# A hybrid decoder layer on 8 cores: order of the gate work, an earlier split of the first weights, and squares summed on VectorE

**Profiler page.** How to read it: one execution, slowest core, us unless ns; L and a number is a source line. 1 busy time by engine, 2 the same in 40 slices (tenths; PEclk the granted TensorE clock), 3 DMA queues, 4 the chain that set the end, 5 groups by cost and what they waited for, 6 DMA issues and landing times.

```text
span 479.3 us, 7895 instructions; the slowest of 8 cores (472.0 to 479.3 us)
## 1 busy us (share of the span) xinstructions
PE 455.7 (95%) x3202; PEld 431.7 (90%) x3202; DVE 290.7 (61%) x532; ACT 207.2 (43%) x348; POOL 95.9 (20%) x55
## 2 busy tenths in 40 slices
PE   7799999999999999999999999999999989996983
PEld 7697679999999999999999999989989989995982
DVE  3323444523772656856775765767766957898386
ACT  4446721421124232212223112258687667766532
POOL 0443400010401111011011020402252150334000
PEclk9899999999999999999999999999999999997998
DMA  8999889660962731121121120024523223061511
GB/s 230 314 313 327 283 240 274 200 178 10 256 212 53 211 90 45 44 89 45 44 90 44 45 89 1 0 31 157 148 89 142 61 84 142 18 237 66 174 46 48
DMA packets 18331, 61.94 MB, mean 129 GB/s; under 512 B 2552, under 2 KB 4216, under 8 KB 17784
## 3 DMA queue, kind: packets, MB, share of 16 engines
q1 hardware_dynamic: 18296, 61.44, 42.4%
HBM read 57.68 MB, written 3.76 MB: 128 GB/s over the span
## 4 chain that ended last, share of the span: by engine, by line
PE 75%; DMA 7%; DVE 7%; ACT 5%; issue 2%; POOL 1%; SPq 1%; DVEq 0%; ACTq 0%
PE bank L542 16%; PE bank L559 16%; PE bank L544 15%; PE bank L543 15%; DMA wraw<-in_w_stream 7%; PE bank L809 3%; DVE cy L1131 2%; DVE r_tva L1507 1%; POOL wlo L522 1%; PE bank L799 1%; PE bank L647 1%; PE bank L826 1%; ACT cy_h L1029 1%; DVE r_tva L1504 1%; PE bank L665 1%
## 5 line engine op out<-in xcount | busy, mean ns | idle before, releaser
L542 PE MATMUL bank<-xs,whi 128*128 128x344 f32 (+1 forms) x432 | 140.7, 326 | 2.5 <-ACT xpad L886 2.4
L543 PE MATMUL bank<-xs,whi 128*128 128x344 f32 (+1 forms) x432 | 137.7, 319 | 0.0
L544 PE MATMUL bank<-xs,wlo 128*128 128x344 f32 (+1 forms) x432 | 137.5, 318 | 0.0
L522 POOL TENSOR_TENSOR wlo<-wraw,whi 128x1024 fp32r<-128x1024 f32 x26 | 67.5, 2595 | 238.4 <-ACT whi L867 238.4
L542 PEld LDWEIGHTS bank<-xs,whi 128*128 128x128 f32 x432 | 81.2, 188 | 4.8 <-ACT xpad L886 3.6
L544 PEld LDWEIGHTS bank<-xs,wlo 128*128 128x128 f32 x432 | 81.2, 188 | 0.0
L543 PEld LDWEIGHTS bank<-xs,whi 128*128 128x128 f32 x432 | 81.2, 188 | 0.0
L1131 DVE SCALAR_TENSOR_TENSOR cy<-xpad,par,cy 128x1031 f32<-128x1031 f32 (+2 forms) x60 | 77.2, 1287 | 2.1
L559 PE MATMUL bank<-x_own,wraw 128*128 128x132 f32 (+1 forms) x544 | 66.5, 278 | 0.0
L559 PEld LDWEIGHTS bank<-x_own,wraw 128*128 128x128 f32 x544 | 63.7, 190 | 2.3 <-issue 2.0
L867 ACT ACTIVATE whi<-wraw 128x1024 fp32r<-128x1024 f32 (+1 forms) x34 | 35.3, 1042 | 20.6 <-DMA wraw<-in_w_stream 17.4
(11 more groups left out here) (297 smaller groups left out, 741.6 us busy)
## 6 DMA issues: line engine op xcount, KB each, us to landing
wraw<-in_w_stream SPq DMA_DIRECT2D x92, 512.0 KB, 6.0
x_raw<-in_xT SPq DMA_DIRECT2D x8, 514.0 KB, 9.2
m_raw<-in_memT SPq DMA_DIRECT2D x2, 512.0 KB, 6.0
ck<-in_cache_k SPq DMA_DIRECT2D x1, 1024.0 KB, 10.9
cv<-in_cache_v SPq DMA_DIRECT2D x1, 1024.0 KB, 8.0
w_rg<-in_w_rg SPq DMA_DIRECT2D x8, 128.0 KB, 3.8
out_mem_v<-vm SPq DMA_DIRECT2D x1, 1024.0 KB, 11.2
out_mem_kT<-kT SPq DMA_DIRECT2D x1, 1024.0 KB, 9.3
```

Of the source, the lines that this page charges most:

```text
L522: nc.gpsimd.tensor_tensor(wlo[:, n % SLOTS, :], wraw[:, n % SLOTS, :], whi[:, hi_slot(n), :].bitcast(F32), ALU.subtract).then_inc(lo_pool, 1)
L542: mm(out, lh, rh, start=first, stop=False, skip_group_check=skip)
L543: mm(out, lh, rl, start=False, stop=False, skip_group_check=skip)
L544: return mm(out, ll, rh, start=False, stop=last, skip_group_check=skip)
```

**Timings so far.**

- median of 3 runs: 481.11 us (480.17 to 482.05)
- the profiled execution, its own time: 481.54 us
- span of the slowest core; of all cores: 479.3 us; 472.0 to 479.3 us
- TensorE, VectorE, ScalarE, GpSimd busy: 455.7, 290.7, 207.2, 95.9 us
- mean of one remainder of 128x1024, GpSimd (L522); VectorE (L1107): 2595 ns; 1401 ns
- share of DMA in 0-12, 12-24, 24-36, 36-48, 48-60 us: 0.83, 0.98, 0.98, 1.00, 0.87
- granted TensorE clock in 14.6-18 and in 439.7-445.5 us: 0.51; 0.56

**Reference program.**

```python
proj = xf @ w_in                                   # all branches
rg_u = causal_conv(rg_x); a = exp(-8 r softplus(-lam)); h = scan(a, sqrt(1 - a*a) * (i * rg_u))
rg_out = h * silu(rg_gate)                         # r, i: sigmoid of block products of rg_u
s_y = ssd(...) * silu(ssd_z)
s_y = s_y * rsqrt(mean(s_y * s_y, over each of 2 groups of 512 channels) + 1e-5)
xa_out = softmax(q @ mem_k) @ mem_v * silu(xa_gate)
mix = concat(rg_out, s_y * norm_g, xa_out) @ w_out
y = layer_norm(2 ** 0.25 * x + mix)
```

**Patch.**

- The first split units are made one entry earlier (three high parts before K 0, a fourth before K 1), and the units of K and V change hands: VectorE makes the remainders of unit 0 and of the odd units, GpSimd of the even ones.
- In the recurrence tiles ScalarE's and GpSimd's gate operand (GH) comes behind the entry `middle`, where ScalarE copies the first third of the projection.
- In the last tile G 7 goes behind GU 6 and GHB 7, and FA 6 goes ahead of GS 7.
- The squares for the RMS mean: VectorE adds the four tiles of a group (YQ), and TensorE multiplies the sum by the mean matrix once; RMS 0 moves from t = 4 to t = 6.
- The channel mean before the LayerNorm: ScalarE copies three banks, VectorE adds them in three halving steps, `r_sum` gets a product of its own, and the mean is made ahead of output tile 5 instead of 3.

```diff
--- before.py
+++ after.py
@@ -119,14 +119,14 @@
         s += [("SQ", t - 1)] if t else []
-        s += [("BC", t + 1)] if t < 3 else [("RMS", 0)] if t == 4 else [("G", 0)] if t == 7 else []
-        s += [("CV", 3 + t) if t < NT - 1 else ("RCV", 0)]
+        s += [("BC", t + 1)] if t < 3 else [("RMS", 0)] if t == 6 else [("G", 0)] if t == 7 else []
+        s += [("CV", 3 + t) if t < NT - 1 else ("RCV", 0)] + ([("YQ", t - 1)] if t else [])
     first, middle, end, copy = thirds("R", 1)
     s += [first, ("ST", 7), middle, ("GH", 0), ("ZS", 7), ("GS", 0), end, ("STS", 1), ("YO", 7), copy, ("GT", 0), ("GU", 0), ("GV", 0),
-          ("SQ", 7), ("G", 1), ("RCV", 1), ("RMS", 1), ("FA", 0)]
+          ("SQ", 7), ("G", 1), ("RCV", 1), ("YQ", 7), ("RMS", 1), ("FA", 0)]
     for i in range(2, NT - 1):
         first, middle, end, copy = thirds("R", i)
-        s += [first, ("GS", i - 1), ("GH", i - 1), middle, ("FB", i - 2), ("FD", i - 2), end, copy, ("RCV", i), ("GT", i - 1), ("G", i),
+        s += [first, ("GS", i - 1), middle, ("GH", i - 1), ("FB", i - 2), ("FD", i - 2), end, copy, ("RCV", i), ("GT", i - 1), ("G", i),
               ("GU", i - 1), ("GV", i - 1)] + ([("OS", 0)] if i == 2 else []) + [("FA", i - 1), ("OR", i - 2)]
     first, middle, end, copy = thirds("R", 7)
-    s += [first, ("GS", 6), ("GH", 6), middle, ("RCA", 7), ("FB", 5), end, ("RCB", 7), copy, ("RCC", 7), ("FD", 5), ("GT", 6), ("GHA", 7),
-          ("G", 7), ("GU", 6), ("GHB", 7), ("GV", 6), ("GHC", 7), ("GS", 7), ("FA", 6), ("OX", 6), ("OX", 7), ("OR", 5), ("GT", 7),
+    s += [first, ("GS", 6), middle, ("GH", 6), ("RCA", 7), ("FB", 5), end, ("RCB", 7), copy, ("RCC", 7), ("FD", 5), ("GT", 6), ("GHA", 7),
+          ("GU", 6), ("GHB", 7), ("G", 7), ("GV", 6), ("GHC", 7), ("FA", 6), ("GS", 7), ("OX", 6), ("OX", 7), ("OR", 5), ("GT", 7),
           ("GU", 7), ("GV", 7), ("OS", 1), ("FA", 7), ("OS", 2), ("FB", 6), ("FD", 6), ("OS", 3), ("FB", 7), ("FD", 7), ("OS", 4),
@@ -196,3 +196,3 @@
 SPLIT = [n for n in range(UNITS) if ORDER[n][0] in ("K", "V", "P", "R")]
-LO_BY_DVE = [n for n in SPLIT if n < 2 * NT and n % 2 == 0]
+LO_BY_DVE = [n for n in SPLIT if n == 0 or n < 2 * NT and n % 2]
 GATES = [s for s in SCHEDULE if s[0] in ("Z", "G")]
@@ -330,2 +330,3 @@
         o_sq = yt
+        y_sq = d_n[:, 0:OT], d_e[:, 0:OT]
         x_flat = x_raw[:].rearrange("p k a t -> p k (a t)")
@@ -334,3 +335,3 @@
         w_copy, w_mean, w_sum = x_flat[:, 3, 0:UNIT], x_flat[:, 3, UNIT:UNIT + P], x_flat[:, 3, UNIT + P:UNIT + P + 1]
-        r_sum, three, total = x_flat[:, 4, 0:OT], x_flat[:, 4, OT:4 * OT], x_flat[:, 4, 4 * OT:5 * OT]
+        r_sum, partial = x_flat[:, 4, 0:OT], x_flat[:, 5, 0:NT * OT]
 
@@ -362,3 +363,3 @@
         seg_done, seg_exp, m_done = sem("seg_done"), sem("seg_exp"), sem("m_done")
-        y_done, sq_done = sem("y_done"), sem("sq_done")
+        y_done, sq_done, sq_summed = sem("y_done"), sem("sq_done"), sem("sq_summed")
         rg_par_dve, rg_par_act, rg_der = sem("rg_par_dve"), sem("rg_par_act"), sem("rg_der")
@@ -369,3 +370,3 @@
         r_summed, w_mean_set = sem("r_summed"), sem("w_mean_set")
-        bank_copied, banks_summed, total_set = sem("bank_copied"), sem("banks_summed"), sem("total_set")
+        bank_copied, total_set = sem("bank_copied"), sem("total_set")
         ln_std, ln_norm = sem("ln_std"), sem("ln_norm")
@@ -574,4 +575,6 @@
                 mm(o[:, 0:OT], w_mean, mix[:, LAST % 2, :], start=True, stop=False)
+                pe.wait_ge(r_summed, 1)
+                mm(o[:, 0:OT], mean_w[:], r_sum, start=False, stop=False)
                 pe.wait_ge(total_set, 1)
-                give(mm(o[:, 0:OT], mean_w[:], total, start=False, stop=True), "SUM", 0, 0)
+                give(mm(o[:, 0:OT], mean_w[:], partial[:, 0:OT], start=False, stop=True), "SUM", 0, 0)
 
@@ -727,6 +730,6 @@
                     pe.wait_ge(mix_done, 3 + i)
-                    if i == LAST:
-                        pe.wait_ge(banks_summed, 1)
                     for ob in range(NT):
-                        if i == LAST and ob == 3:
+                        if i == LAST and ob % 3 == 0:
+                            pe.wait_ge(bank_copied, ob // 3 + 1)
+                        if i == LAST and ob == 5:
                             channel_mean()
@@ -830,6 +833,4 @@
                     o = take("RMS", i, 0)
-                    for t in range(4 * i, 4 * i + 4):
-                        pe.wait_ge(sq_done, t + 1)
-                        last = mm(o[:, 0:OT], mean_w[:], EA[:, t, :], start=t == 4 * i, stop=t == 4 * i + 3)
-                    give(last, "RMS", i, 0)
+                    pe.wait_ge(sq_summed, 3 * i + 3)
+                    give(mm(o[:, 0:OT], mean_w[:], y_sq[i], start=True, stop=True), "RMS", i, 0)
                 elif kind in GATE_PARTS:
@@ -900,3 +901,3 @@
                 if n is not None:
-                    hi_units(min(n + 2, SPLITS) if n < 2 else split_due(n))
+                    hi_units(SPLITS + n if n < 2 else split_due(n))
                     if NT <= n < 2 * NT:
@@ -1008,3 +1009,3 @@
                     act.wait_ge(y_done, i + 1)
-                    fn(EA[:, i, :], yt[:, i, :], ACT.Square).then_inc(sq_done, 1)
+                    fn(y_sq[i // 4] if i % 4 == 0 else EA[:, i, :], yt[:, i, :], ACT.Square).then_inc(sq_done, 1)
                 elif kind == "RMS":
@@ -1037,3 +1038,3 @@
                     if i == 1:
-                        act.wait_ge(*filled("RMS", 1, 0))
+                        act.wait_ge(sq_summed, 6)
                     c0, c1 = GATE_THIRDS[GATE_PARTS[kind]]
@@ -1073,4 +1074,5 @@
                     fn(w_mean, ones[:], ACT.Copy, scale=w_sum).then_inc(w_mean_set, 1)
-                    act.wait_ge(out_step, out_number("OR", LAST - 1))
-                    fn(three, bank[:, 1, 0:3 * OT], ACT.Copy).then_inc(bank_copied, 1)
+                    for bk, (t0, t1) in enumerate(OUT_TILES):
+                        act.wait_ge(out_step, out_number(*(("OS", LAST) if bk == 2 else ("OR", LAST - 1))))
+                        fn(partial[:, t0 * OT:t1 * OT], bank[:, bk, 0:(t1 - t0) * OT], ACT.Copy).then_inc(bank_copied, 1)
                 elif kind == "LN":
@@ -1152,3 +1154,3 @@
                 if n is not None:
-                    lo_units(min(n + 2, SPLITS) if n < 2 else split_due(n))
+                    lo_units(SPLITS + n if n < 2 else split_due(n))
                 if kind == "K":
@@ -1476,2 +1478,8 @@
                     stt(y, y, 0.5, gate[:, i % 2, :], ALU.mult, ALU.mult).then_inc(y_done, 1)
+                elif kind == "YQ" and i % 4:
+
+                    dve.wait_ge(sq_done, i + 1)
+                    if i > 1:
+                        dve.wait_ge(sq_summed, i // 4 * 3 + i % 4 - 1)
+                    tt(y_sq[i // 4], y_sq[i // 4], EA[:, i, :], ALU.add).then_inc(sq_summed, 1)
                 elif kind == "RMS":
@@ -1518,12 +1526,6 @@
 
-                    dve.wait_ge(bank_copied, 1)
-                    tt(three, three, bank[:, 0, 0:3 * OT], ALU.add).then_inc(banks_summed, 1)
-                    dve.wait_ge(banks_summed, 1)
-                    step(tt(total, three[:, 0:OT], three[:, OT:2 * OT], ALU.add))
-                    step(tt(total, total, three[:, 2 * OT:3 * OT], ALU.add))
-                    dve.wait_ge(r_summed, 1)
-                    step(tt(total, total, r_sum, ALU.add))
-                    dve.wait_ge(out_step, out_number("OS", LAST))
-                    step(tt(total, total, bank[:, 2, 0:OT], ALU.add))
-                    tt(total, total, bank[:, 2, OT:2 * OT], ALU.add).then_inc(total_set, 1)
+                    dve.wait_ge(bank_copied, 3)
+                    for w in (4 * OT, 2 * OT):
+                        step(tt(partial[:, 0:w], partial[:, 0:w], partial[:, w:2 * w], ALU.add))
+                    tt(partial[:, 0:OT], partial[:, 0:OT], partial[:, OT:2 * OT], ALU.add).then_inc(total_set, 1)
                 elif kind == "LN":
```

**Estimate beforehand.** TensorE was taken to bound the kernel, 455.7 of 479.3 us busy. Terms of 7.0 + 2.5 + 1.7 + 1.3 + 0.4 = 12.9 us took 481.1 to about 468.2; the prediction was 468.5 us, range 464.5 to 474.5.

**After the run.** Faster: a run takes 1.5% less time than it did.

The changed kernel took 473.35 us (median of four runs, 473.14 to 474.37), beside 480.64 us for the kernel before (four runs, 480.17 to 482.05). The ratio is 0.9848 with a 95% interval of [0.9821, 0.9874]: 7.3 us faster, where the sum of the prediction was 12.9 us.

The account below looks back on a forecast made before the run.

Parts of the forecast that it names:

- The order in the last tile: Last attention products: gate 7 behind GU 6 and FA 6 ahead of GS 7 remove a 4.5 us bank wait; 7.0 us gained.
- The bound: Last attention products: bounded by the mix of recurrence 5 (done at 438.2), they start near 440 instead of 447.2 us.
- The squares: RMS mean: six mean products fewer, 12 records of 0.114 us, with the VectorE sums off the path; 1.3 us gained.
- The start: First split units: TensorE's waits for GpSimd's remainder and half clock could give 3.5 us; 2.5 counted because the DMA is busy.
- The gate operand behind the copy: Recurrence tiles: copying the projection first removes most of four TensorE waits of 2.4 us in total; 1.7 us gained.
- The final mean: Channel mean before the LayerNorm: it ends some 0.4 us earlier.

**Why the forecast had the direction and range right and the sum too large.**

The kernel became 7.3 us faster (480.64 to 473.35 us, ratio 0.9848 [0.9821, 0.9874]), within the forecast range of 464.5 to 474.5 us, but the likeliest case was 468.5 us and the sum 12.9 us. The main cause of the gain is the new order in the last tile (6.6 us with this order alone), and the main cause of the shortfall is the sum of squares on VectorE (3.2 us lost alone, where 1.3 us were forecast as gained).

**The order in the last tile (forecast 7.0 us): right.** The prediction said that the last attention products wait 4.5 us for a bank that the gate product of tile 7 frees, run at a low clock after it, and that the whole last chain hangs on them. With this order alone put into the kernel before, the time fell by 6.6 us (ratio 0.9863 [0.9834, 0.9892]); with it alone undone in the changed kernel, 6.7 us of the 7.4 us gained in the mean core span went. The bound was right too: the output product of recurrence 5 waits 0.44 us for its mix, so the rest is set by VectorE's recurrence, not by the bank.

**The squares (forecast 1.3 us gained): wrong, and the largest miss.** The prediction counted six mean products fewer, 12 records of 0.114 us, and said that "the six VectorE sums are off the path". The first group behaved so (0.67 us gained between two marks). In the second group the last sum is on the path. It lasts 0.29 us but stands behind a convolution on VectorE's list, while before TensorE needed only ScalarE's square. In the trace of the changed kernel that square was ready at 316.35 us and the sum began at 319.32 us (core 6); TensorE waited 2.43 us and then ran 3 us at half clock. With the squares alone put into the kernel before the time rose by 3.2 us (ratio 1.0066 [1.0036, 1.0096]), and with them alone undone in the changed kernel the mean core span fell by 3.0 us, so this term was off by 4.5 us, most of the 5.6 us by which the sum was too large. The step that failed was costing an operation by its length and not by its place in the order of its engine. The trace of the kernel before could have shown it: on core 0 it has VectorE busy with the convolution (`cy`) from 318.2 to 323.0 us, and the mean product at 320.8 us:

```profile
318.24 0.81 DVE L1129 TENSOR_SCALAR cy<-xpad,par 128x1031 f32<-128x1031 f32 x1
...
319.09 3.95 DVE L1131 SCALAR_TENSOR_TENSOR cy<-xpad,par,cy 128x1031 f32<-128x1031 f32 x3
...
320.80 1.06 PE L833 MATMUL bank<-EA,mean_w 128*128 128x132 f32 x8
```

A later place for the product removed the wait for the sum and brought back 1.2 of the 3.0 us. TensorE then waited 1.7 us for ScalarE, whose two table loads for the root stood ahead of the next copy.

**The start (forecast 2.5 us): right.** The products for dt start 2.65 us earlier (mean of eight cores), and with the start alone undone the mean core span rose by 2.5 us. The DMA, 98 to 100% busy there, did not take it back. On the way one core still waited 1.8 us, for the memory tokens' load, the others 0.7 to 1.5 us for VectorE's remainder of the second unit.

**The gate operand behind the copy (forecast 1.7 us): the size was wrong.** Alone it gave 0.7 us, with an interval from 1.6 us gained to 0.1 us lost. The waits for the copied projection did go (from 1.6 to 0.1 us in the mean of the eight cores), but 1.9 us of waits for the mix took their place, and the stretch from the output product of recurrence 0 to that of recurrence 4 kept its length: 74.97 us before, 75.29 us after. The prediction took each wait as a loss of its own. The runs point to one cause behind both: in these tiles ScalarE waited up to 4.7 us for a weight unit to land, 16.9 us in four waits on the slowest core, and both the copy and the root for the scan came behind that. When a load that stood ahead of that unit in the DMA queue's order was put behind it, ScalarE's waits for landings and TensorE's waits in these tiles were all gone. The slowest core was 3.2 us faster, and cores 0 to 3 were 2.6 us faster in the mean, than in a kernel without that edit, which also lacked the gate operand's move; the share of that move was not tested. The kernel before had these waits of ScalarE as well, here on core 0 between 330 and 420 us:

```profile
ACT whi L867 <- DMA wraw<-in_w_stream: 13.5, 4, 4.6
```

**The final mean (forecast 0.4 us): right by the trace, not tested alone.** From the end of the last mix to the first step of the LayerNorm it was 2.71 us (465.37 to 468.08) and is 2.20 us (459.15 to 461.35), each on the slowest core. The other kernels bear it out: from the output product of recurrence 6 to the end of the span, the four traces with the old mean took 17.8 to 17.9 us (mean of the cores) and the five with the new one 17.3 to 17.5 us (the chip with the lower clock is left out).

Added up, the parts measured alone or undone give 6.6 + 2.5 + 0.7 - 3.2, with 0.5 us of the final mean 7.1 us, beside 7.3 us measured. Without the squares the full change would have been near 470 us: with the squares alone undone, one run took 469.72 us, where the kernel before took 482.05 us on the same chip.

**What to carry to other kernels.**

An operation moved to an engine with spare time costs its place in that engine's list, not its length: look at what stands ahead of it there at the moment when its result is wanted. If a long operation stands there, the last partial result could go by the old way; that was not tried here. A wait that a change removes may be one face of a common cause; when the same tile has another chain to the same engine, follow both back, here to the landing of a weight unit, before counting the wait as a gain. An order that gives back a bank earlier paid twice here: for the wait of 4.5 us and for the low clock after it, at which the attention products took 6.67 us instead of 3.76 us.

**What the hardware showed that was not expected.**

Some operations of VectorE and GpSimd that run at the same time hold each other up. In the kernel before, VectorE's product of 128x1031 (1.23 us elsewhere) took 3.46 us while GpSimd made a remainder in its usual 2.39 us. In the changed kernel the scan took 4.16 us instead of 2.31 us, and the remainder 3.35 us. Core 0, VectorE and GpSimd, before and then after:

```profile
409.50 2.39 POOL L522 TENSOR_TENSOR wlo<-wraw,whi 128x1024 fp32r<-128x1024 f32 x1
409.53 3.46 DVE L1504 TENSOR_TENSOR r_tva<-r_tva,r_sq 128x1031 f32<-128x1031 f32 x1 [3.69 <-ACT r_sq L1065]
```

```profile
409.04 3.35 POOL L523 TENSOR_TENSOR wlo<-wraw,whi 128x1024 fp32r<-128x1024 f32 x1
...
410.39 4.16 DVE L1515 TENSOR_TENSOR_SCAN r_tva<-r_tva 128x1031 f32<-128x1031 f32 x1
```

The Trainium skill, "GPSIMD Engine Reference", section "Specifications", says that GpSimd's interfaces to SBUF are shared with VectorE and that instructions of VectorE with two SBUF inputs contend for them; the trace agrees (3.46 against 1.23 us). By these rows the delay is not a general slowing: the product, begun just behind the remainder (409.53 against 409.50 us), ends 1.10 us after it, and the scan ends 2.16 us after the remainder that it meets, each about its own length later.

The time of the same program differs between cores of one execution more than the whole effect of some parts: 466.7 to 472.3 us after the change, while the cores are only 1.6 us apart at the last chunk states (299.0 to 300.6 us). In between, the waits of TensorE between 330 and 430 us differ by core, from 0 to 3.4 us. The kernel with the earlier landing of the weights had no such waits; whether the landing alone makes the spread was not tested.
